# A tile's border: the finished sums are copied out before, not after, the next tile's first slot pair

## The chip, the cores and the metric

The kernel runs on one core of one Trainium2 chip. The metric is the device time of one execution in microseconds (us); the kernel before was timed in three runs, and the median of the three counts. The engines are called TensorE (PE), VectorE (DVE), ScalarE (ACT), GpSimd (POOL) and SyncE (SP), as in the rows of the profile. All arithmetic is in 32-bit floating point.

## The reference

A decoder trunk of two layers over 512 tokens of width 1024. Each layer first mixes tokens (dilated window attention, a diagonal state space model and latent attention side by side) and then retrieves experts. The change touches only the second half. For every token, eight heads pick 16 experts each out of 16384, so 128 in all, and each expert is one row u of a first table and one row v of a second:

```python
def block(args):
    xt, et, gt = args
    act = jax.nn.gelu(jnp.einsum('td,tkd->tk', xt, u_tab[et]).astype(jnp.float32))
    return jnp.einsum('tk,tkd->td', gt * act, v_tab[et].astype(jnp.float32))
```

Here `xt` is the normed activation, `et` the picked experts and `gt` their softmax weights. The result, times a gate, is added to the residual.

## The kernel before, in words

**Tiles and slots.** 512 tokens make four tiles of 128, and two layers make eight tiles in a row, numbered k = 0 to 7. A tile has 128 slots: slot s brings, for each of its 128 tokens (one per partition), the row pair [u, v] of its s-th expert, 8 KB a token and 1 MB a slot. Slots are worked on in 64 pairs. A border is the point between two tiles; there are seven, numbered by the tile that begins, and the end of the last tile.

**The ring.** POOL issues one gather a slot (L565) into a ring of eight buffers. A gather into a buffer waits until TensorE is done with the slot that stood there eight slots earlier (semaphore `summed`).

**One pair.** VectorE's `pair` waits for the two gathers to land, multiplies the u halves with the activation and sums (L1671, two dot products), and multiplies the two results with the weights (L1674). ScalarE's `pair` makes the gelu of them (L1206, L1209, L1214) and scales a folded identity with each (L1221): that is a diagonal of 64 columns, `DIAG`. TensorE's `pair` multiplies these diagonals with the v halves (L897) and adds into four banks of PSUM, banks 0 to 3, over all 64 pairs of the tile. The first pair of a tile starts the sums anew, so the old ones must be out by then.

**The border.** When all 128 slots of a tile are summed, ScalarE copies banks 0 and 1 (`sides`, L1226) and VectorE banks 2 and 3 (`sides`, L1678) into the SBUF buffer `SIDES`. Both wait for `summed` to reach the tile's last slot. TensorE waits for both copies ahead of the first pair of the next tile, and after that pair adds the two halves of the sums into banks 6 and 7 (`fold_sides`, L910). VectorE's `finish` (L1686, L1687) multiplies these with the gate and adds the residual; it stands behind pair 2 of the new tile, and SyncE's store of the result and its load of a later tile's input wait for it.

**The order of the work.** Each engine runs one list of instructions in order. The lists are written by loops over tiles and pairs, and between two pairs `feed.upto(step)` lets out pieces of background work that are due by then. The background of tile k+1 (projections, attention, output projection, routing) runs beside the pairs of tile k; the routing of a tile's later heads is still running on VectorE in the first pairs of the same tile. `PHASE[k]`, the step of a tile's first pair, is 64 k. The background due just before a border comes ahead of pair 0 of the new tile, and that due with pair 0 comes after it:

```python
feed.upto(PHASE[k] - 1)
for i in range(PAIRS):
    pair(k, i)
    if k > 0 and i == 0:
        sides(k - 1)
```

On both engines the copy thus stands behind pair 0 of the new tile. After the last tile `sides` is called once more, outside the loop.

Of the kernel before, what the change touches and what calls it, by code (L numbers as in the profile page):

```python
# [150 lines left out]
def lots_of(j):  # L151

    ends = list(itertools.accumulate(GROUPS_OF[j]))
    return [(e - n, e) for e, n in zip(ends, GROUPS_OF[j])]


def lots_before(j):

    return sum(len(g) for g in GROUPS_OF[:j])
# [68 lines left out]
def build(nc, a, out):  # L228
    outer = ExitStack()
    with outer:  # L230
# [694 lines left out]
        def act_program(act):  # L925
# [276 lines left out]
            def pair(k, i):  # L1202
                m = PAIRS * k + i
                b = m % ((RING + 1) // 2)
                act.wait_ge(dotted, 2 * m + 2)
                act.activation(SQY[:, b, :], Y[:, b, :], ACT.Square, scale=GELU_S / GELU_T).then_inc(squared, 1)  # L1206
                act.wait_ge(squared, m + 1)
                for q in range(2):
                    th = link.mark(act.activation(TH[:, b, q:q + 1], SQY[:, b, q:q + 1], ACT.Tanh,  # L1209
                                                  scale=Y[:, b, q:q + 1], bias=Y[:, b, q:q + 1]))  # L1210
                act.wait_ge(gated, m + 1)
                act.wait_ge(act_step, th)
                for q in range(2):
                    w = link.mark(act.activation(W[:, b, q:q + 1], TH[:, b, q:q + 1], ACT.Identity,  # L1214
                                                 scale=G[:, b, q:q + 1], bias=G[:, b, q:q + 1]))
                act.wait_ge(act_step, w)
                for q in range(2):
                    n = 2 * m + q
                    if n >= DIAGS:
                        act.wait_ge(summed, n - DIAGS + 1)  # L1220
                    act.activation(DIAG[:, n % DIAGS, :], fold[:, :], ACT.Copy, scale=W[:, b, q:q + 1])\  # L1221
                        .then_inc(diag_in, 1)

            def sides(k):
                act.wait_ge(summed, SLOTS * (k + 1))
                act.activation(SIDES[:, 0, :, :], PS[:, 0:2, :], ACT.Copy).then_inc(sides_a, 1)  # L1226
# [4 lines left out]
            for k in range(TILES):  # L1231
                feed.upto(PHASE[k] - 1)
                for i in range(PAIRS):
                    pair(k, i)
                    if k > 0 and i == 0:
                        sides(k - 1)
                    feed.upto(PHASE[k] + i)
            sides(TILES - 1)

        def dve_program(dve):  # L1240
# [421 lines left out]
            def pair(k, i):  # L1662
                m = PAIRS * k + i
                b = m % ((RING + 1) // 2)
                assert batched >= lots_before(k) + 1 + max(
                    g for g, (h0, _) in enumerate(lots_of(k)) if TOPK * h0 <= 2 * i + 1)
                for q in range(2):
                    n = 2 * m + q
                    dve.wait_ge(ring_in[n % RING], 16 * (n // RING + 1))
                    row = ring[n % RING][:, 0:D]  # L1670
                    dve.scalar_tensor_tensor(row, row, GELU_T, H2[:, k % 2, :], ALU.mult, ALU.mult,  # L1671
                                             accum_out=Y[:, b, q:q + 1]).then_inc(dotted, 1)
                dve.wait_ge(dotted, 2 * m + 2)
                dve.tensor_tensor(G[:, b, :], Y[:, b, :], GATE[:, k % 2, 2 * i:2 * i + 2], ALU.mult).then_inc(gated, 1)  # L1674

            def sides(k):
                dve.wait_ge(summed, SLOTS * (k + 1))
                dve.tensor_copy(SIDES[:, 1, :, :], PS[:, 2:4, :]).then_inc(sides_d, 1)  # L1678

            def finish(k):  # L1680
                dve.wait_ge(folded, k + 1)
                if k >= 1:
                    dve.wait_ge(xf_out, 16 * k)
                dve.wait_ge(ad_out, ada_done(k // T, 5))
                sums = PS[:, 6:8, :]
                link(dve.tensor_tensor(sums, sums, MOD[:, 3, :].rearrange("p (b c) -> p b c", b=2), ALU.mult))  # L1686
                dve.tensor_tensor(HM[:, :].rearrange("p (b c) -> p b c", b=2),  # L1687
                                  XM[:, k % 2, :].rearrange("p (b c) -> p b c", b=2), sums, ALU.add).then_inc(x_done, 1)
# [3 lines left out]
            for k in range(TILES):  # L1692
                feed.upto(PHASE[k] - 1)
                for i in range(PAIRS):
                    pair(k, i)
                    if k > 0 and i == 0:
                        sides(k - 1)
                    if k > 0 and i == 2:
                        finish(k - 1)
                    feed.upto(PHASE[k] + i)  # L1700
# [3 lines left out]
        with nc.Block() as block:  # L1704
            @block.sync
            def _(sp):
                sp_program(sp)

            @block.gpsimd
            def _(pool):  # L1710
                pool_program(pool)

            @block.tensor
            def _(pe):
                pe_program(pe)

            @block.scalar
            def _(act):
                act_program(act)

            @block.vector
            def _(dve):
                dve_program(dve)
# [73 lines left out]
```

## Time and profile before

| what | value |
|---|---|
| three runs | 3295.83, 3296.18, 3300.63 us; median 3296.18 |
| profiled execution | span 3298.0 us, the only time that the page gives for it |
| TensorE busy | 2373.4 us (72%) |
| VectorE busy | 2303.5 us (70%) |
| ScalarE busy | 1451.2 us (44%) |
| POOL busy | 1131.4 us (34%) |
| data moved | 1316.02 MB, mean 399 GB/s; the gathers are 79.2% of the 16 transfer engines' span |

The span runs from the first to the last instruction of one profiled execution. Busy shares are averages over stretches with different limits; what a change at the borders is worth is read at the borders.

### The profile page before, as it was taken

The page shows a single profiled execution, that of the slowest core. Times are in us where ns is not written, and L with a number is a line of the kernel's source. Part 1 is how long each engine was busy: PE and PEld are TensorE (multiplying, and loading weights), DVE is VectorE, ACT ScalarE, POOL GpSimd, SP SyncE. Part 2 cuts the span into 40 slices and gives each one's busy share as a digit, 9 for nine tenths or more (in the row PEclk, how much of TensorE's full clock was granted, in tenths as well). Part 3 has the DMA queues.
Part 4 walks back from the last instruction along what each step waited for, and adds up shares of the span by engine and source line. Part 5 has one row for each costly group of instructions (what it writes and reads, how often), then busy time and mean ns, then how long its engine had stood idle before and what let it go on. Part 6 is the DMA issues. An engine that isn't in the chain of part 4 may idle for free.

```text
span 3298.0 us, 45379 instructions
## 1 busy us (share of the span) xinstructions
PE 2373.4 (72%) x15412; PEld 1174.7 (36%) x15412; DVE 2303.5 (70%) x6374; ACT 1451.2 (44%) x4685; POOL 1131.4 (34%) x1028
## 2 busy tenths in 40 slices
PE   7667777677785778767777677867778588865555
PEld 5453334243351434323334233423334143431111
DVE  5278746887669875788357985688766886678554
ACT  2324443345534465344443445434553445434443
POOL 0013333333433333333233333333343333334443
PEclk9878889788986988878888788888898798887777
DMA  8569999999999999999999999999999999999998
GB/s 313 213 244 397 415 420 419 406 410 419 420 418 395 415 405 387 418 411 419 419 417 418 393 418 420 419 407 408 418 421 418 407 410 418 420 416 385 421 421 343
DMA packets 202141, 1316.02 MB, mean 399 GB/s; under 512 B 23901, under 2 KB 38157, under 8 KB 48822
## 3 DMA queue, kind: packets, MB, share of 16 engines
q0 software_dynamic: 147456, 1073.81, 79.2%
q1 hardware_dynamic: 54454, 239.32, 18.2%
q8 instruction: 122, 2.00, 0.2%
q14 instruction: 109, 0.89, 0.1%
HBM read 1308.83 MB, written 6.51 MB: 399 GB/s over the span
## 4 chain that ended last, share of the span: by engine, by line
DMA 35%; PE 24%; DVE 23%; ACT 6%; issue 4%; POOL 3%; ACTq 0%; SPq 0%; POOLq 0%; DVEq 0%
DMA ringbuf<-in_p_uv,IDX 32%; PE PS L897 12%; DVE ringbuf L1671 11%; PE PS L836 3%; POOL ringbuf L565 3%; PE PS L684 2%; DMA WB<-in_p_wi 2%; ACT v_th L1209 2%; PE PS L864 2%; ACT DIAG L1221 1%; DVE I L1564 1%; ACT v_w L1214 1%; PE PS L643 1%; PE PS L599 1%; DVE T L1562 1%
## 5 line engine op out<-in xcount | busy, mean ns | idle before, releaser
L565 POOL DMA_INDIRECT ringbuf<-in_p_uv,IDX x1024 | 1131.2, 1105 | 2140.3 <-PE PS L897 1762.8
L897 PE MATMUL PS<-ringbuf,DIAG 64*64 64x512 f32 x8192 | 1295.4, 760 | 754.3 <-ACT DIAG L1221 730.8
L1671 DVE SCALAR_TENSOR_TENSOR ringbuf<-ringbuf,H 128x1024 f32<-128x1024 f32 x1024 | 1236.0, 1222 | 623.7 <-DMA ringbuf<-in_p_uv,IDX 620.7
L897 PEld LDWEIGHTS PS<-ringbuf,DIAG 64*64 64x64 f32 x8192 | 311.7, 158 | 1458.2 <-ACT DIAG L1221 998.0
L1206 ACT ACTIVATE v_sq<-v_y 128x2 f32<-128x2 f32 x512 | 104.2, 203 | 1413.2 <-DVE ringbuf L1671 1412.8
L1214 ACT ACTIVATE v_w<-v_th,v_g 128x1 f32<-128x1 f32 x1024 | 340.6, 379 | 48.0 <-ACT v_th L1209 0.4
L1209 ACT ACTIVATE v_th<-v_sq,v_y 128x1 f32<-128x1 f32 x1024 | 340.5, 380 | 17.2
L1221 ACT ACTIVATE DIAG<-fold,v_w 128x64 f32<-128x64 f32 x1024 | 300.3, 340 | 16.6
L864 PEld LDWEIGHTS PS<-HT,WB 128*128 128x128 f32 x1856 | 224.1, 201 | 65.3 <-issue 60.8
L864 PE MATMUL PS<-HT,WB 128*128 128x128 f32 x1856 | 234.9, 287 | 0.3 <-DMA WB<-in_p_wq 0.3
L684 PE MATMUL PS<-WB,HT 128*128 128x256 f32 (+2 forms) x816 | 179.6, 376 | 48.0 <-DMA WB<-in_p_wi 44.7
L684 PEld LDWEIGHTS PS<-WB,HT 128*128 128x128 f32 x816 | 148.2, 199 | 103.3 <-DMA WB<-in_p_wi 68.0
L1501 DVE CUSTOM_DVE_ANT_0 PB<-PS,BM 128x128 f32<-128x128 f32 (+3 forms) x96 | 47.0, 491 | 144.2 <-PE PS L759 120.4
L1674 DVE TENSOR_TENSOR v_g<-v_y,GATE 128x2 f32<-128x2 f32 x512 | 82.3, 161 | 17.8
L1562 DVE MAX8 T<-SC 128x8 f32<-128x128 f32 x256 | 74.0, 289 | 18.1 <-ACT SC L1161 13.7
L1671 DVE DVE_READ_ACCUMULATOR ringbuf<-ringbuf,H 128x1 f32 x1024 | 83.9, 82 | 0.0
L1113 ACT ACTIVATE PT<-PS 128x128 f32<-128x128 f32 (+3 forms) x96 | 40.6, 423 | 84.2 <-PE PS L767 84.1
L1564 DVE FIND_INDEX8 I<-T,SC 128x8 uint32<-128x128 f32 x256 | 72.9, 285 | 0.0
L1122 ACT ACTIVATE PB<-PB,NMX 128x128 f32<-128x128 f32 (+3 forms) x96 | 53.1, 553 | 43.1 <-DVE NMX L1501 43.0
L836 PE MATMUL PS<-KEEP,HT 128*128 128x256 f32 x256 | 61.5, 395 | 3.7 <-ACT HT L1148 3.7
L599 PE MATMUL PS<-WB,CBC 128*32 128x256 f32 x512 | 40.9, 444 | 26.3 <-issue 26.3
L836 PE MATMUL PS<-WB,HT 128*128 128x256 f32 x256 | 59.2, 385 | 0.0
(277 smaller groups left out, 2317.6 us busy)
## 6 DMA issues: line engine op xcount, KB each, us to landing
WB<-in_p_wq SPq DMA_DIRECT2D x58, 1024.0 KB, 12.2
WB<-in_p_wi SPq DMA_DIRECT2D x37, 1024.0 KB, 9.5
WB<-in_p_ada SPq DMA_DIRECT2D x36, 1024.0 KB, 10.0
WB<-in_p_wo SPq DMA_DIRECT2D x16, 1024.0 KB, 9.5
ringbuf<-in_p_uv,IDX POOLq DMA_INDIRECT x1024, 12.8
WF<-in_p_ada SPq DMA_DIRECT2D x12, 1024.0 KB, 8.6
WB<-in_p_wi SPq DMA_DIRECT2D x14, 768.0 KB, 9.1
SKT<-in_p_sk SPq DMA_DIRECT2D x64, 128.0 KB, 8.5
```

The lines of the kernel that those rows point to most:

```text
L565: pool.indirect_dma_start(out=ring[n % RING], out_offset=None, in_=table, in_offset=bass.IndirectOffsetOnAxis(ap=IDX[:, k % 2, s:s + 1], a ...
L684: last = pe.matmul(PS[:, 4 + i % 2, 0:w], HT[:, k, :], weights(n)[:, k * w:(k + 1) * w], start=(k == 0), stop=(k == KD - 1))
L836: last = pe.matmul(PS[:, 6 + i % 2, 0:WIDE], HT[:, k, :], wt[:, k * WIDE:(k + 1) * WIDE], start=(k == 0), stop=(k == KD - 1))
L864: last = pe.matmul(PS[:, 4 + i % 2, h * P:(h + 1) * P], weights(n)[:, k * WIDE + h * P:k * WIDE + (h + 1) * P], HT[:, k, :], start=(k == 0 ...
L897: mm = pe.matmul(PS[half:half + HALF, 2 * c + r, :], DIAG[r * HALF:(r + 1) * HALF, (n + q) % DIAGS, :], row[r * HALF:(r + 1) * HALF, D + c ...
L1206: act.activation(SQY[:, b, :], Y[:, b, :], ACT.Square, scale=GELU_S / GELU_T).then_inc(squared, 1)
L1209: th = link.mark(act.activation(TH[:, b, q:q + 1], SQY[:, b, q:q + 1], ACT.Tanh, scale=Y[:, b, q:q + 1], bias=Y[:, b, q:q + 1]))
L1214: w = link.mark(act.activation(W[:, b, q:q + 1], TH[:, b, q:q + 1], ACT.Identity, scale=G[:, b, q:q + 1], bias=G[:, b, q:q + 1]))
L1221: act.activation(DIAG[:, n % DIAGS, :], fold[:, :], ACT.Copy, scale=W[:, b, q:q + 1])\
L1562: step(dve.max(tops[:, part], values))
L1564: step(dve.max_index(places[:, part], tops[:, part], values))
L1671: dve.scalar_tensor_tensor(row, row, GELU_T, H2[:, k % 2, :], ALU.mult, ALU.mult, accum_out=Y[:, b, q:q + 1]).then_inc(dotted, 1)
```

## The change

On ScalarE and on VectorE the call of `sides` moves ahead of the call of `pair` in the loop, so that at each of the seven borders the copy stands ahead of the new tile's first pair, and behind the background that is due before the border. TensorE's list, POOL's and SyncE's are the same, and so are all instructions, waits and semaphores. In the first part of the diff the loop is ScalarE's, in the second VectorE's.

```diff
--- before.py
+++ after.py
@@ -1231,9 +1231,9 @@
             for k in range(TILES):
                 feed.upto(PHASE[k] - 1)
                 for i in range(PAIRS):
-                    pair(k, i)
                     if k > 0 and i == 0:
                         sides(k - 1)
+                    pair(k, i)
                     feed.upto(PHASE[k] + i)
             sides(TILES - 1)
 
@@ -1692,9 +1692,9 @@
             for k in range(TILES):
                 feed.upto(PHASE[k] - 1)
                 for i in range(PAIRS):
-                    pair(k, i)
                     if k > 0 and i == 0:
                         sides(k - 1)
+                    pair(k, i)
                     if k > 0 and i == 2:
                         finish(k - 1)
                     feed.upto(PHASE[k] + i)
```

## Rows read from the trace of the kernel before

**Rows 1.** Page of the profile: span, busy tenths of the transfer engines in 40 slices

```profile
span 3298.0 us, 45379 instructions
...
DMA  8569999999999999999999999999999999999998
```

**Rows 2.** Waits, whole span: engine line, waited for: us in total, times, longest

```profile
DVE ringbuf L1671 <- DMA ringbuf<-in_p_uv,IDX: 620.7, 483, 4.3
...
PE PS L897 <- ACT SIDES L1226: 22.2, 7, 3.7
```

**Rows 3.** Chain that ended last, 2560:2600 us, border 6: start, us, what

```profile
2585.58 0.59 ACT DIAG L1221 x2
...
2586.21 3.58 PE PS L897 x16
2589.82 1.22 DVE SIDES L1678
2591.04 0.21 DVE T L1562
```

**Rows 4.** Waits of VectorE in 2520:2589, 2590:2672 and 1407:1484 us, in turn

```profile
DVE ringbuf L1671 <- DMA ringbuf<-in_p_uv,IDX: 15.5, 10, 3.2
...
DVE ringbuf L1671 <- DMA ringbuf<-in_p_uv,IDX: 0.9, 1, 0.9
...
DVE ringbuf L1671 <- DMA ringbuf<-in_p_uv,IDX: 5.5, 3, 3.3
```

**Rows 5.** Timeline, VectorE, border 3: start, us, engine, line, operation, tiles, shapes, count

```profile
1405.11 1.22 DVE L1671 SCALAR_TENSOR_TENSOR ringbuf<-ringbuf,H 128x1024 f32<-128x1024 f32 x1
...
1407.59 1.22 DVE L1678 COPY SIDES<-PS 128x1024 f32<-128x1024 f32 x1
1408.73 0.28 DVE L1562 MAX8 T<-SC 128x8 f32<-128x128 f32 x1
...
1412.15 1.21 DVE L1671 SCALAR_TENSOR_TENSOR ringbuf<-ringbuf,H 128x1024 f32<-128x1024 f32 x1
```

**Rows 6.** Timeline, TensorE, border 3 (in brackets: idle before, who ended it)

```profile
1404.36 2.70 PE L897 MATMUL PS<-ringbuf,DIAG 64*64 64x512 f32 x16 [2.65 <-ACT DIAG L1221]
1410.76 3.69 PE L897 MATMUL PS<-ringbuf,DIAG 64*64 64x512 f32 x16 [3.69 <-ACT SIDES L1226]
...
1416.87 1.95 PE L897 MATMUL PS<-ringbuf,DIAG 64*64 64x512 f32 x16
```

**Rows 7.** Timeline, VectorE, copies at borders 1, 2, 4 and 7

```profile
636.22 1.22 DVE L1678 COPY SIDES<-PS 128x1024 f32<-128x1024 f32 x1
...
1016.79 1.22 DVE L1678 COPY SIDES<-PS 128x1024 f32<-128x1024 f32 x1 [0.21 <-PE PS L897]
...
1820.92 1.22 DVE L1678 COPY SIDES<-PS 128x1024 f32<-128x1024 f32 x1
...
2965.73 1.22 DVE L1678 COPY SIDES<-PS 128x1024 f32<-128x1024 f32 x1 [0.29 <-PE PS L897]
```

**Rows 8.** Timeline, TensorE, last pair before borders 1, 4 and 7

```profile
632.97 2.72 PE L897 MATMUL PS<-ringbuf,DIAG 64*64 64x512 f32 x16 [2.62 <-ACT DIAG L1221]
...
1817.69 3.02 PE L897 MATMUL PS<-ringbuf,DIAG 64*64 64x512 f32 x16 [2.63 <-ACT DIAG L1221]
...
2962.13 3.50 PE L897 MATMUL PS<-ringbuf,DIAG 64*64 64x512 f32 x16 [4.29 <-ACT DIAG L1221]
```

**Rows 9.** Timeline, ScalarE, border 3, its copy

```profile
1409.70 1.00 ACT L1226 ACTIVATE SIDES<-PS 128x1024 f32<-128x1024 f32 x1
```

**Rows 10.** Timeline, POOL, border 3, the gather into pair 0's first slot

```profile
1415.04 0.94 POOL L565 DMA_INDIRECT ringbuf<-in_p_uv,IDX  x1 [5.51 <-PE PS L897]
```

**Rows 11.** Windows at border 3: stretch, us, busy us (instructions) by engine, PEclk, DMA share, GB/s

```profile
1407.00:1415.00 8.00, 4.31 (x22) 1.09 (x20) 7.62 (x28) 3.45 (x10) 1.91 (x2) 0.50 1.01 420
1415.00:1417.00 2.00, 2.00 (x12) 0.51 (x12) 1.86 (x9) 1.70 (x6) 1.65 (x2) 0.84 0.91 324
1417.00:1425.00 8.00, 4.45 (x32) 0.90 (x31) 7.83 (x17) 3.04 (x11) 2.84 (x4) 0.84 0.97 383
```

## The prediction

> **What bounds the kernel now.** I read the page first. The span is 3298.0 us and the transfer engines are 90% busy or more in nearly every slice of it [rows 1]. So for most of the time the kernel is bound by bringing in table rows, and a change can only cost or gain where these engines run dry, or where something else sets the pace for a while. Next the waits, to see whether the borders are such a place. VectorE waits 620.7 us in total for rows of the ring to land, and TensorE waits 22.2 us, seven times, for ScalarE's copy at a border: 3.17 us a border [rows 2].
>
> The chain of waits across border 6 (tile 5 to tile 6, near 2590 us) tells more. ScalarE scales the last two diagonals of the old tile, TensorE works on them until 2589.79, VectorE's copy follows at once at 2589.82, and from there the chain stays on VectorE [rows 3]. The new tile's first two dot products do not stand on that chain: VectorE did them just before, while TensorE was still finishing. They are hidden there, and this is what the change is about.
>
> Then the waits of VectorE by stretch. In the 69 us before border 6 it waited for landing rows ten times, 15.5 us in all; in the 82 us after that border only once, 0.9 us [rows 4]. So after a border VectorE sets the pace, since it still routes the new tile's later heads between the pairs, and it has no idle time in which a delay could go. Before a border the transfers set the pace.
>
> **The change, part by part.** One call moves on VectorE and one on ScalarE, at seven borders (the copies after the last tile stay where they are). No instruction, transfer or semaphore is added or removed. Each copy needs the finished sums of the old tile, and each engine works strictly in order, so what changes is what stands behind that wait.
>
> VectorE, border 3. Before: the two dot products and the small product of pair 0 start at 1405.11 and the next instruction, the copy, at 1407.59, so pair 0 occupies VectorE for 2.48 us; the copy holds it for 1.14 us, until the next instruction at 1408.73 [rows 5]. TensorE's last matmuls of the old tile end at 1404.36 + 2.70 = 1407.06 [rows 6]. Where the copy really waits for them it starts about 0.09 us after their end (border 6: 2589.79 in the chain as against 2589.82; I take 0.09 from 2962.13 + 3.50 = 2965.63 and the copy at 2965.73) [rows 3, 7, 8]. After the change VectorE arrives at the copy at 1405.11, idles until 1407.15, copies until 1408.29, and does pair 0 until 1410.77. It was done with both at 1408.73. Cost at border 3: 2.04 us.
>
> The same for the others. Where the copy waited for TensorE already, it starts no sooner, and pair 0 comes behind it in full: 2.48 us. That is so at borders 2, 5, 6 and 7 (the first and the last of these four stand in the rows) [rows 7]. At border 1 TensorE ended at 632.97 + 2.72 = 635.69 and the copy began at 636.22, so it moves up by 0.44 us and the cost is 2.04; at border 4, 1817.69 + 3.02 = 1820.71 and 1820.92, the copy moves up by 0.12 and the cost is 2.36 [rows 7, 8]. Sum: 4 x 2.48 + 2.36 + 2 x 2.04 = 16.4 us.
>
> ScalarE. Its copy came after the new pair's diagonals, at 1409.70, and took 1.00 us [rows 9]; TensorE's first matmuls of the new tile waited for that copy [rows 6]. Now the copy comes first and runs beside VectorE's, off the path. What is late next is the new pair itself: TensorE's gap no longer ends with a copy, but with the diagonals, whose dot products have only just begun. From the first dot product of pair 1 (1412.15) to its first matmul (1416.87) there are 4.72 us [rows 5, 6]. So the gap becomes 0.09 + 1.14 + 4.72 = 5.95 us in place of 3.17, 2.78 us more, or 19.5 us over seven borders. Pair 0's two ring slots come free that much later.
>
> Queues behind the waiting copy. On VectorE: pair 0, then the routing of the current tile, then later pairs and the residual at pair 2; ScalarE, TensorE and POOL wait for these in turn. On ScalarE: pair 0's activations, which have nothing to do before the dot products anyway. On TensorE: the matmuls of the new pair and behind them those that add the halves of the sums (L910); they come later by the same 2.8 us, and the residual on VectorE that reads their result shifts by 2.0 to 2.5 us too, so no new wait there. On POOL: the gather into the slot of pair 0 had waited 5.51 us for TensorE and was issued at 1415.04 [rows 10]; it now comes 2.8 us later. SyncE's queue is not moved past anything; its loads after the border hang on that residual and shift with it.
>
> Is there cover on the transfer side? In the 8 us after TensorE's end at border 3 the engines still run at 420 GB/s on gathers issued earlier. In the next 2 us they fall to 324, and the 8 us after that hold 383 [rows 11]. So the gathers in flight are used up just as the next one arrives, and a gather that comes 2 us later leaves the engines empty for about as long. The bytes that remain are the same. From both sides, then: 16.4 us by VectorE's order, 19.5 us by the release of the slots, and 0 at the least if the transfers had spare time. I take 16.4, since VectorE is the engine with no idle time behind the border, and keep the ends for the range.
>
> TensorE's clock. In the 8 us after border 3 the granted clock is 0.50, the 1.2 GHz level, and pair 0's matmuls take 3.69 us after an idle time of 3.69 us; pair 1's take 1.95 us, soon after [rows 6, 11]. The Trainium skill, page "TensorE: Matmul & The Clock Gate", section "HAM oscillation — how this bites in real kernels", says that idle stretches between bursts of matmuls send the engine back to its lower clock, so that each next burst starts slow. By that rule the longer gap speaks against the change beyond what I count; by the rows pair 0 is slow already, and the sum stays as it is; what the rule could add at pair 1 is priced with the second rival.
>
> **Result of the sum.** 3298.0 + 16.4 = 3314.4 us for the profiled execution's span. The page gives no other time for that execution; its span is 1.8 us above the median of the three runs (3296.18) and inside their spread. On the median: 3312.6 us, +0.5%.
>
> **The rivals.**
> - *Hidden by the transfers.* If the ring (eight rows) holds enough landed rows, and the transfers make up for the hole, the delay is swallowed by a later wait for landing rows. For it: border 3, where the 77 us after the border hold three such waits of 5.5 us in all, one of 3.3 us, more than the 2.04 us lost there [rows 4]. Against it: at border 6 the only wait is 0.9 us, and a wait for a transfer does not shrink when the transfer itself was issued late. Cost 0 to 5 us (two borders in full): 3296 to 3301.
> - *TensorE's longer gap costs more than VectorE's order.* The slots' release decides, 19.5 us, 3315.7; and if the lower clock also catches pair 1, which would then take 3.69 in place of 1.95, that is 1.74 us x 7 = 12.2 us on top: 3327.9. For it: the gap nearly doubles. Against it: a slow pair delays only gathers, and VectorE does not wait for rows right after a border. Between 3316 and 3328.
> - *Faster: the copies end TensorE's gap sooner.* If the two copies, and no longer the new pair, are what TensorE waits for, its gap falls from 3.17 us to 0.09 + 1.14 and some issue time, 1.3 us: 7 x 1.87 = 13.1 us saved, 3283.1. This decides only where the new pair's diagonals are ready when VectorE's copy ends. The rows put 4.72 us between the first dot product and the matmul, and the dot products now begin after the copy, so I hold it nearly excluded.
>
> **How the numbers follow.** Forecast as worked out 0.78 (its own range 3307 to 3319, from 2 us less at two borders up to the release bound with some spread); hidden by the transfers 0.11; more than VectorE's order 0.08; faster 0.03. A measurement of this kernel can tell about 0.2%, 6.6 us, from no change. Faster by more than that is the third rival alone, 0.03; within it the first rival, 0.11; slower the rest, 0.86. The range for 8 times in 10 is 3301 to 3323: it leaves out most of the hidden case, the upper part of the clock case and the faster one, some 0.18. The predicted time is the forecast's, 3312.6.
>
> **What would show it.** In the chain across a border, the order should be TensorE's last matmuls, VectorE's copy, then the two dot products of pair 0 (2.3 us) now on the chain, then the rest of VectorE's work. VectorE should show an idle time of 2.0 to 3 us before each of seven copies, released by TensorE (what it loses there, plus the 0.2 to 0.3 us it waited already [rows 7]). TensorE's wait at the borders should be put down to diagonals, not to ScalarE's copy, and be near 5.9 us each. The rate of transfer should fall below 324 GB/s some 8 to 12 us behind a border. I am wrong if VectorE's idle time before the copies is there and the span has not grown, or if rows land late behind the borders and VectorE waits for them more than now.

## The result, and the profile after

The changed kernel took 3319.84 us in the median (3314.39 to 3322.64), the kernel before 3297.43 us beside it: the ratio is 1.0063, with an interval of 1.0049 to 1.0077. Measured again later it was 1.0052 (1.0039 to 1.0065). So the change costs 17 to 21 us. The profiled execution has a span of 3319.7 us, 21.7 more than that of before.

First the waits of the whole span (engine and line, waited for: us in total, times, longest).

```profile
DVE ringbuf L1671 <- DMA ringbuf<-in_p_uv,IDX: 643.7, 496, 4.6
...
ACT SIDES L1226 <- PE PS L897: 28.6, 8, 3.8
DVE SIDES L1678 <- PE PS L897: 24.5, 8, 4.2
```

TensorE's wait for ScalarE's copy [rows 2] is gone from the list. Both copies now wait for TensorE at all eight ends of a tile. VectorE's 24.5 us contain 4.2 us at the end of the last tile, as before, so the seven borders hold 20.3 us. The first row is 23.0 us above [rows 2], but not because of the borders: in the first 60 us behind the seven of them VectorE waits 4.9 us for rows, against 5.5 before. Later in a tile it waits longer for rows, and 17.9 us less at a step of the background (L1501). The kernel with ScalarE's order alone, below, has the same shift (13.6 us more for rows, 14.0 us less there) and loses no time. Now the chain across border 6, to be read against [rows 3] (start, us, what).

```profile
2601.69 0.59 ACT DIAG L1221 x2
2602.28 0.04 issue
2602.33 3.76 PE PS L897 x16
2606.09 0.02 issue
2606.11 1.22 DVE SIDES L1678
2607.33 2.30 DVE ringbuf L1671 x4
2609.63 0.02 issue
2609.66 0.16 DVE v_g L1674
2609.82 0.22 DVE T L1562
```

The two dot products of pair 0 (2.30 us with their read-outs) now stand on the chain, between the copy and the routing. The timeline of VectorE at border 3 shows the same with the idle time, against [rows 5] (in brackets: idle before, and who ended it).

```profile
1415.31 1.22 DVE L1678 COPY SIDES<-PS 128x1024 f32<-128x1024 f32 x1 [2.96 <-PE PS L897]
1416.45 1.22 DVE L1671 SCALAR_TENSOR_TENSOR ringbuf<-ringbuf,H 128x1024 f32<-128x1024 f32 x1
...
1418.94 0.29 DVE L1562 MAX8 T<-SC 128x8 f32<-128x128 f32 x1
...
1422.36 1.21 DVE L1671 SCALAR_TENSOR_TENSOR ringbuf<-ringbuf,H 128x1024 f32<-128x1024 f32 x1
```

VectorE sat idle for 2.96 us ahead of the copy, where before it did pair 0. TensorE at the same border, against [rows 6]:

```profile
1411.53 3.69 PE L897 MATMUL PS<-ringbuf,DIAG 64*64 64x512 f32 x16 [4.35 <-ACT DIAG L1221]
1421.28 3.69 PE L897 MATMUL PS<-ringbuf,DIAG 64*64 64x512 f32 x16 [6.06 <-ACT DIAG L1221]
...
1427.73 1.95 PE L897 MATMUL PS<-ringbuf,DIAG 64*64 64x512 f32 x16
```

TensorE's gap, its idle time between the last matmul of a tile and the first of the next, is 6.06 us, ended by the diagonals and no longer by a copy; it was 3.69. The gather into pair 0's slot waited 7.08 us for TensorE in place of 5.51, and comes 10.3 us behind TensorE's last matmul in place of 8.0 [rows 6, 10]:

```profile
1425.56 0.94 POOL L565 DMA_INDIRECT ringbuf<-in_p_uv,IDX  x1 [7.08 <-PE PS L897]
```

And the windows behind border 3 (stretch, us, busy us by engine, granted clock, share and GB/s of the transfers), against [rows 11]:

```profile
1415.00:1423.00 8.00, 1.94 (x12) 0.61 (x12) 7.38 (x23) 3.14 (x8) 2.68 (x2) 0.50 1.02 424
1423.00:1425.00 2.00, 2.00 (x14) 0.38 (x8) 1.97 (x7) 0.22 (x2) 0.00 (x0) 0.50 0.52 217
1425.00:1433.00 8.00, 6.10 (x40) 1.70 (x40) 7.76 (x20) 4.02 (x13) 3.75 (x4) 0.88 0.78 276
```

For 8 us the transfers run on at 424 GB/s from gathers issued earlier. Then they fall to 217 (324 before) and 276 (383 before): the gathers come later, and there is a hole.

I use this hole as an account for all kernels, with 420 GB/s, the rate of the full stretch in [rows 11], as the full rate. From the windows behind the seven borders I sum (420 - GB/s) / 420 x length, the time by which the transfers fall short, once over the first 30 us and once over 30 to 80 us after TensorE's last matmul of a tile. One border as an example, border 6 of the changed kernel:

```profile
2606.00:2613.00 7.00, 0.94 (x9) 0.37 (x10) 6.58 (x22) 3.14 (x8) 2.69 (x2) 0.50 0.98 379
2613.00:2618.00 5.00, 5.00 (x22) 1.28 (x16) 4.79 (x17) 2.12 (x7) 1.67 (x2) 0.50 0.34 105
2618.00:2626.00 8.00, 4.65 (x36) 1.03 (x32) 7.83 (x17) 3.05 (x11) 3.23 (x4) 0.99 0.93 365
2626.00:2636.00 10.00, 5.50 (x32) 1.31 (x32) 9.52 (x38) 3.96 (x14) 3.31 (x3) 0.62 1.01 390
2636.00:2686.00 50.00, 36.33 (x226) 18.22 (x222) 47.05 (x146) 24.30 (x77) 19.94 (x18) 0.81 0.98 400
```

The second row alone is (420 - 105) / 420 x 5 = 3.75 us. The table has the sums of one profiled execution each (added up from sums rounded to 0.1 us), TensorE's mean gap at the seven borders, and the measured ratio to the kernel before.

| kernel | gap us | short 0 to 30 | short 30 to 80 | sum, against before | ratio, interval | ratio in us |
|---|---|---|---|---|---|---|
| before | 3.2 | 16.3 | 14.0 | 30.3 | | |
| changed | 6.1 | 37.0 | 12.9 | +19.6 | 1.0063 (1.0049 to 1.0077) | +21 |
| changed, again | 6.1 | 33.8 | 11.7 | +15.2 | 1.0052 (1.0039 to 1.0065) | +17 |
| ScalarE only | 3.5 | 15.1 | 15.7 | +0.5 | 0.9996 (0.9986 to 1.0006) | -1 |
| VectorE only | 6.9 | 38.8 | 5.1 | +13.6 | 1.0051 (1.0036 to 1.0066) | +17 |
| wait filled | 6.9 | 37.5 | 8.6 | +15.8 | 1.0053 (1.0036 to 1.0069) | +17 |
| copies on ScalarE | 3.9 | 24.2 | 7.0 | +0.9 | 1.0011 (1.0002 to 1.0019) | +4 |
| VectorE's copy later | 7.1 | 39.6 | 11.2 | +20.5 | 1.0062 (1.0049 to 1.0075) | +20 |
| the same, again | 7.0 | 39.2 | 8.2 | +17.1 | 1.0053 (1.0038 to 1.0069) | +17 |
| release alone | 7.3 | 40.9 | 2.0 | +12.6 | 1.0040 (1.0027 to 1.0054) | +13 |
| VectorE busy | 3.1 | 28.2 | 14.9 | +12.8 | 1.0040 (1.0027 to 1.0053) | +13 |
| both later | 7.4 | 39.3 | 10.7 | +19.7 | 1.0047 (1.0032 to 1.0062) | +15 |
| half first | 2.2 | 14.0 | 16.5 | +0.2 | 1.0001 (0.9992 to 1.0010) | 0 |
| both sooner | 3.5 | 12.3 | 15.4 | -2.6 | 0.9990 (0.9979 to 1.0000) | -3 |

The account, which is of one execution, and the measured time, a ratio of medians, agree within 5 us in every line. Against the span of the very execution that it was read from the account is off by up to 6.2 us (the changed kernel again: span 21.4 us longer, account 15.2), and two executions of the same kernel differ by 3.4 and 4.4 us. So differences of 2 or 3 us between sums of this table say nothing by themselves. Gaps, and other sums over seven borders below, are added up from the timelines' rows.

### The profile page after: what moved, and what is told of

It reads as the page before. It is cut to its first block, busy times and chain, and to the rows that moved or that the text cites. A ratio compares the mean times of both kernels' runs of the same rounds, so it can differ in the third digit from the quotient of the medians.

```text
span 3319.7 us, 45379 instructions
## 1 busy us (share of the span) xinstructions
PE 2369.8 (71%) x15412; PEld 1174.3 (35%) x15412; DVE 2303.9 (69%) x6374; ACT 1450.0 (44%) x4685; POOL 1145.1 (34%) x1028
## 3 DMA queue, kind: packets, MB, share of 16 engines
q1 hardware_dynamic: 54454, 239.32, 18.1%
## 4 chain that ended last, share of the span: by engine, by line
DMA 35%; DVE 24%; PE 22%; ACT 6%; issue 4%; POOL 3%; ACTq 0%; POOLq 0%; DVEq 0%
DMA ringbuf<-in_p_uv,IDX 33%; PE PS L897 12%; DVE ringbuf L1671 12%; POOL ringbuf L565 3%; PE PS L836 3%; PE PS L684 2%; PE PS L864 2%; DMA WB<-in_p_wi 2%; ACT v_th L1209 2%; ACT DIAG L1221 1%; ACT v_w L1214 1%; DVE I L1564 1%; PE PS L643 1%; DVE T L1562 1%; PE PS L599 1%
## 5 line engine op out<-in xcount | busy, mean ns | idle before, releaser
L565 POOL DMA_INDIRECT ringbuf<-in_p_uv,IDX x1024 | 1144.9, 1118 | 2148.4 <-PE PS L897 1764.2
L1501 DVE CUSTOM_DVE_ANT_0 PB<-PS,BM 128x128 f32<-128x128 f32 (+3 forms) x96 | 47.0, 490 | 126.3 <-PE PS L759 109.7
L1674 DVE TENSOR_TENSOR v_g<-v_y,GATE 128x2 f32<-128x2 f32 x512 | 82.4, 161 | 17.7
L1562 DVE MAX8 T<-SC 128x8 f32<-128x128 f32 x256 | 74.0, 289 | 18.1 <-ACT SC L1161 13.7
## 6 DMA issues: line engine op xcount, KB each, us to landing
ringbuf<-in_p_uv,IDX POOLq DMA_INDIRECT x1024, 12.6
```

Source lines behind the costliest of these rows:

```text
L565: pool.indirect_dma_start(out=ring[n % RING], out_offset=None, in_=table, in_offset=bass.IndirectOffsetOnAxis(ap=IDX[:, k % 2, s:s + 1], a ...
L1562: step(dve.max(tops[:, part], values))
```

## The experiments

The theory of the prediction (A) was that VectorE's lost time decides. Its rival (B, later C) was that the late release of the ring's slots decides. A third (D), made on the way, is that both lead to the same hole.

**ScalarE only.** The kernel before, with the first part of the diff alone.

```diff
-                    pair(k, i)
                     if k > 0 and i == 0:
                         sides(k - 1)
+                    pair(k, i)
                     feed.upto(PHASE[k] + i)
```

> ScalarE's copy ahead of pair 0, VectorE's order as before. Theory A (the time is lost on VectorE, which waits idle for TensorE's last matmuls while pair 0's dot products stand behind the copy): VectorE does as before, so no change, within 3 us of before. Theory B (the time is lost because TensorE's gap at the border is longer, so that ring slots come free later): ScalarE's copy ends about 1.1 us after TensorE's last matmuls and pair 0's activations come behind it, TensorE's gap goes from 3.2 to about 3.7 us, 7 x 0.5 = 3 to 4 us slower.

Measured 0.9996: ScalarE's part costs nothing that shows. The gap rose only to 3.5 us, since ScalarE's copy and activations merely changed places.

**VectorE only.** The kernel before, with the second part of the diff alone.

```diff
-                    pair(k, i)
                     if k > 0 and i == 0:
                         sides(k - 1)
+                    pair(k, i)
                     if k > 0 and i == 2:
```

> VectorE's copy ahead of pair 0, ScalarE's order as before (its copy behind pair 0's activations). Theory A: VectorE as in the changed kernel, so the whole loss, 19 us slower than before. Theory B: TensorE now waits for pair 0's diagonals and for ScalarE's copy behind them, gap about 7.0 us in place of 3.2, 7 x 3.8 = 27 us slower than before, 7 us slower than the changed kernel.

Measured 1.0051, not distinguishable from the changed kernel. So the cost is VectorE's part. The gap grew to 6.9 us, and the extra 7 us that B asked for that did not show; B's size fell here.

**Wait filled.** The changed kernel, but VectorE does its due background ahead of the copy.

```diff
                     if k > 0 and i == 0:
+                        feed.upto(PHASE[k])
                         sides(k - 1)
                     pair(k, i)
```

> The changed order on both engines, but VectorE first does the background work that is due with pair 0 (about 3.3 us of routing), then its copy, then pair 0. Theory A: that work fills the wait of 2.8 to 3 us, VectorE loses nothing, so the time goes back to that of before, within 4 us. Theory B: pair 0's dot products start even later, TensorE's gap is about 7 us, 27 us slower than before.

Theory A failed here: measured 1.0053. VectorE's timeline at border 6 has the copy without any idle time before it,

```profile
2599.55 1.20 DVE L1678 COPY SIDES<-PS 128x1024 f32<-128x1024 f32 x1
2600.67 1.21 DVE L1671 SCALAR_TENSOR_TENSOR ringbuf<-ringbuf,H 128x1024 f32<-128x1024 f32 x1
```

and TensorE's there a gap of 7.10 us:

```profile
2605.50 3.69 PE L897 MATMUL PS<-ringbuf,DIAG 64*64 64x512 f32 x16 [7.10 <-ACT DIAG L1221]
```

VectorE did not lose its time at the copy any more; the kernel was as slow all the same. The loss had moved: VectorE now waits 7.5 us for the residual's input (L1686) at the seven borders, where it did not wait before, and 18.1 us for landing rows in the first 60 us behind them, against 5.5 before. B's direction was right here, its 27 us was not.

**Copies on ScalarE.** The order of before; ScalarE copies all four banks.

```diff
 # ScalarE, sides
                 act.activation(SIDES[:, 0, :, :], PS[:, 0:2, :], ACT.Copy).then_inc(sides_a, 1)
+                act.activation(SIDES[:, 1, :, :], PS[:, 2:4, :], ACT.Copy).then_inc(sides_d, 1)
...
 # VectorE, sides
-                dve.wait_ge(summed, SLOTS * (k + 1))
-                dve.tensor_copy(SIDES[:, 1, :, :], PS[:, 2:4, :]).then_inc(sides_d, 1)
+                pass
```

> Order of before, but ScalarE copies all four banks (two copies of 1.0 us) and VectorE none. Theory A: VectorE is rid of 1.14 us a border and of the 1.3 us in all that its copies waited, 7 x 1.14 + 1.3 = 9 us faster than before (0.28%). Theory B: TensorE's gap grows by the second copy, 7 x 1.0 = 7 us slower than before.

Measured 1.0011: both theories missed. In the account the hole of the first 30 us grew by 7.9 us, as B said, and the shortage of the next 50 us fell by 7.0. That fall is not shown to be VectorE's gain: in the kernel with the release alone, below, it is 12.0, and VectorE gains nothing there. What is shown is that VectorE's waits for rows in the first 60 us behind the borders rose from 5.5 to 16.4 us, so that what it won at the copies was given back in waits for rows. A part of the 4 us lies outside the borders. The copies after the last tile are both ScalarE's too, and from TensorE's last matmul to the end of L910 there it took 5.8 us in this execution, 3.4 before (TensorE's last rows, this kernel's, then those of before):

```profile
3286.38 3.69 PE L897 MATMUL PS<-ringbuf,DIAG 64*64 64x512 f32 x16 [1.95 <-ACT DIAG L1221]
3292.20 3.68 PE L910 MATMUL PS<-SIDES,fold 128*64 128x512 f32 x8 [2.13 <-issue]
```

```profile
3287.12 1.95 PE L897 MATMUL PS<-ringbuf,DIAG 64*64 64x512 f32 x16 [1.67 <-ACT DIAG L1221]
3290.49 1.94 PE L910 MATMUL PS<-SIDES,fold 128*64 128x512 f32 x8 [1.42 <-ACT SIDES L1226]
```

Of these 2.5 us, 0.7 are the longer wait for the copies and 1.7 the longer matmuls. From here on I took the two theories as chains that meet in the gathers (D).

**VectorE's copy later.** The order of before, but VectorE's copy behind pair 1.

```diff
                     pair(k, i)
-                    if k > 0 and i == 0:
+                    if k > 0 and i == 1:
                         sides(k - 1)
```

> Order of before on ScalarE; VectorE's copy one pair later, behind pair 1 instead of pair 0, so VectorE never waits for TensorE and loses nothing, but TensorE's gap at the border grows to about 7 us and pair 0's slots come free that much later. Theory A (VectorE's lost time alone): no change, 0 to 2 us faster. Theory C (the transfers run dry behind the border for as long as TensorE's first pair frees its slots later): the hole in the transfers 7 to 12 us behind the border triples as in the changed kernel, 13 to 18 us slower.

Measured 1.0062, somewhat over what C expected, and A's "no change" failed. The hole 7 to 12 us behind the border did triple: 20.8 us in the seven borders, against 6.7 before. The waits of this kernel, TensorE's first, then VectorE's:

```profile
PE PS L897 <- DVE SIDES L1678: 49.6, 7, 7.7
```

```profile
DVE PS L1686 <- PE PS L910: 12.1, 8, 2.1
```

The second row takes something from the first: 2.1 us of it are at the end of the last tile, as before, but 10.0 us at the seven borders are new. VectorE's residual waits for the halves that TensorE adds behind pair 0, so this kernel delays VectorE as well. Its waits for rows in the first 60 us behind the borders rose too, from 5.5 to 16.4 us. It was run again beside a later one:

> The kernel with VectorE's copy behind pair 1, again, beside the one with both delays: 0.62% slower than before, as measured, by all theories; what counts is the difference between the two, 13 us if delays add, under 5 us by theory D.

Measured 1.0053; what the run beside it showed stands with that one below.

**VectorE busy.** The order of before, and two useless sums behind each of the seven copies.

```diff
+        SINK = place("SINK", [P, 2])
...
                 dve.tensor_copy(SIDES[:, 1, :, :], PS[:, 2:4, :]).then_inc(sides_d, 1)
+                if k < TILES - 1:
+                    for i in range(2):
+                        dve.tensor_reduce(SINK[:, i:i + 1], H2[:, (k + 1) % 2, :], AX.X, ALU.add)
```

> Order of before, and behind each of the seven copies VectorE sums one 128x1024 buffer twice into a sink that nobody reads, about 2.3 us in which it does nothing useful; TensorE's gap at the border and the release of pair 0's slots stay as they are. Theory A: VectorE has no idle time behind a border, so 7 x 2.3 = 16 us slower. Theory C: the first hole in the transfers does not grow, later slots come free 2.3 us later and part of that is absorbed, under 8 us slower.

Measured 1.0040, +13 us. VectorE's timeline at border 6 shows the sums with 2.33 us:

```profile
2600.87 1.22 DVE L1679 COPY SIDES<-PS 128x1024 f32<-128x1024 f32 x1 [0.24 <-PE PS L898]
2602.01 2.33 DVE L1682 TENSOR_REDUCE SINK<-H 128x1 f32<-128x1024 f32 x2
```

TensorE's gap stayed at 3.1 us. So time lost on VectorE alone is enough: 13 of the 16 us that were put in came out. The hole moved back: 12 to 20 us behind the border the transfers are short 18.5 us in the seven borders, against 7.2 before, and 7 to 12 us behind it 5.8 against 6.7. C's "under 8 us" was wrong.

**The changed kernel again**, beside the three others of that session.

> The changed kernel once more, on the same chip as the three beside it. All theories: 16 to 22 us slower than before (0.5 to 0.7%). TensorE's last pair before a border, which VectorE now waits for, should take between 2.0 and 3.7 us by the clock it is granted; if it is shorter on the whole than in the first trace (25.4 us for seven), VectorE's wait is shorter by the same amount.

Measured 1.0052. TensorE's last pair before a border took 24.1 us for the seven, against 25.4 in the first trace and 22.6 before; VectorE waited 18.8 us ahead of its copies, against 20.3. The one fell by 1.3 us and the other by 1.5, together as expected.

**Half first.** The order of before; TensorE begins pair 0 with the banks that VectorE copies.

```diff
-                if k > 0 and i == 0:
-                    pe.wait_ge(sides_a, k)
+                early = k > 0 and i == 0
+                if early:
                     pe.wait_ge(sides_d, k)
                 pe.wait_ge(diag_in, n + 2)
-                for c in range(2):
+                for c in (1, 0) if early else (0, 1):
+                    if early and c == 0:
+                        pe.wait_ge(sides_a, k)
...
-                        if c == 1:
+                        if c == (0 if early else 1):
                             mm.then_inc(summed, 1)
```

> Order of before on VectorE and ScalarE; in the first pair behind a border TensorE does the matmuls into banks 2 and 3 first and waits for VectorE's copy alone before them, and for ScalarE's copy only before those into banks 0 and 1. The gap falls from 3.2 to about 2.3 us and pair 0 ends up to 0.9 us sooner. Theory A: no change, within 2 us. Theory C: 7 x 0.9, some 4 to 6 us faster than before (0.12 to 0.18%).

Measured 1.0001. The gap did fall, by 0.9 us on the mean, but the 4 to 6 us that C expected did not come. In the account the first hole is 2.3 us less and the shortage from 30 to 80 us 2.5 more, both too small to be told from one execution. A release that was sooner gained nothing by itself.

**Both sooner.** Copies on ScalarE, and TensorE waits for the second copy only ahead of the second half of pair 0.

```diff
 # the kernel with the copies on ScalarE
                 if k > 0 and i == 0:
                     pe.wait_ge(sides_a, k)
-                    pe.wait_ge(sides_d, k)
                 pe.wait_ge(diag_in, n + 2)
                 for c in range(2):
+                    if k > 0 and i == 0 and c == 1:
+                        pe.wait_ge(sides_d, k)
```

> ScalarE copies all four banks (VectorE none), and TensorE waits for the first copy ahead of pair 0's matmuls into banks 0 and 1 and for the second only ahead of those into banks 2 and 3. Theory A (VectorE alone): 9 us faster, as was expected of the kernel in which ScalarE copies all. Theory C (release alone): gap about 2.8 us in place of 3.2, 7 x 0.4 = 3 us faster. Theory D (both the order on VectorE and the release of the slots feed the same gathers, and either alone, when later, makes the hole, while either alone, when sooner, gains nothing): VectorE is sooner by 1.1 to 1.6 us a border and the release by 0.4, so 7 x 0.4 to 7 x 1.1, 3 to 8 us faster (0.1 to 0.25%).

Measured 0.9990, with an interval that ends at 1.0000. It has the lowest ratio of all, at the lower edge of what D and C expected, and whether it beats the kernel before is not settled. So it is not shown that being sooner on both chains pays. The gap did not fall in this execution (3.5 us on the mean); A's 9 us did not come.

**Both later.** The useless sums and VectorE's copy behind pair 1 together.

```diff
 # the kernel with the useless sums
-                    if k > 0 and i == 0:
+                    if k > 0 and i == 1:
                         sides(k - 1)
```

> The two delays that each made the kernel slower alone, put together: VectorE's copy behind pair 1 (0.62% slower alone) and the 2.3 us of useless sums behind that copy (0.40% slower alone). If the two add (two separate losses): 1.0%, 33 us slower than before. Theory D (two ways to the same hole in the transfers, which counts once, the longer delay deciding): 0.6 to 0.75%, 20 to 25 us slower.

Measured 1.0047, and 1.0053 for the kernel with the later copy alone beside it. The delays do not add: 1.0% lies far outside the interval. D's own range, 0.6 to 0.75%, was too high as well. The residual's wait at the borders, 10.0 us and 11.4 us in the two executions of the later copy, is gone here, because the sums stand in its place. So the fair comparison is with the release alone (next) and with VectorE busy, neither of which has that wait: 13 us each, and 15 us together.

**Release alone.** VectorE's copy behind pair 1, and the residual behind pair 4, so that it no longer waits.

```diff
 # the kernel with VectorE's copy behind pair 1
-                    if k > 0 and i == 2:
+                    if k > 0 and i == 4:
                         finish(k - 1)
```

> The kernel with VectorE's copy behind pair 1, and the residual (L1686, L1687) behind pair 4 instead of pair 2. There VectorE had waited about 1.4 us a border for the added halves of the sums, 10 us in all, so its loss was not the late release of the slots alone; that wait should now be gone. What is left is the release alone, TensorE's gap of 7 us. Theory A (VectorE's lost time is what counts, the late slots cost nothing by themselves): back to the time of before, within 5 us. Theory C and D (late slots alone are enough): 10 to 18 us slower, with new waits of VectorE for landing rows 20 to 60 us behind a border.

Measured 1.0040, +13 us. VectorE's waits in this kernel:

```profile
DVE ringbuf L1671 <- DMA ringbuf<-in_p_uv,IDX: 652.9, 496, 4.3
...
DVE PS L1686 <- PE PS L910: 2.1, 1, 2.1
```

The residual's wait at the borders is gone. Waits for landing rows ahead of the dot products, in the first 60 us behind the seven borders, sum to 18.9 us in this trace, to 5.5 in that of before and to 4.9 in that of the changed kernel. Border 1 as an example: before there is no such wait in these 60 us, here it is one of 3.2 us (window 639.7 to 699.7 us):

```profile
DVE ringbuf L1671 <- DMA ringbuf<-in_p_uv,IDX: 3.2, 1, 3.2
```

The difference, 13.4 us, is near the measured loss, 13 us in the median; the span of this one execution is 18.2 us above that of before. Slots that come free late are enough by themselves, and the loss then shows as VectorE waiting for rows.

## Why the prediction was right, point by point

**Direction and chain: right; the size owes something to luck.** It named slower, 3312.6 in 3301 to 3323; 3319.8 was measured. The chain has the order that it described, the copies wait 2.8 to 3.0 us at each border, released by TensorE, and TensorE's gap is ended by the diagonals, at 6.06 us where 5.95 was worked out. The transfers fall to 217 GB/s behind the 8 us, under the 324 that it named. ScalarE's part is off the path, as said. But 3319.8 lies just above the forecast's own range, 3307 to 3319, and inside that of the second rival, 3316 to 3328; the ratio of the second measurement, put on the 3296.18 us that the forecast started from, gives 3313.3, inside the first and outside the second. So the time alone does not choose between 16.4 and 19.5 us. What the prediction had wrong is that one of the two decides.

**The term that was mis-sized is VectorE's wait.** The sum had 16.4 us lost there, which with the 1.3 us that the copies had waited before makes 17.7 us of waiting; measured were 20.3 in the first trace and 18.8 in the second. The sum took the length of TensorE's last pair from the trace of before, 22.6 us for the seven borders (three of them in [rows 6, 8]: 2.70, 2.72 and 3.02 us). In the changed kernel they took 25.4, each of them 3.5 to 3.7. These are the same sixteen matmuls; how long they take goes with the granted clock while they run (last section), and differs from one execution to the next: 21.6 us in the trace with ScalarE's order alone, 24.1 in the changed kernel's second one. While pair 0 stood ahead of the copy, it covered a pair that ran slow; now VectorE waits for the end of that pair, whatever its length.

**The choice between the two bounds was not one between two.** The prediction took 16.4 by VectorE's order rather than 19.5 by the slots' release, because VectorE has no idle time behind a border. The runs show that either is enough alone: 13 us for each (VectorE busy, release alone), and that they do not add (both later). A row can be gathered only when VectorE and then TensorE are through with the slot, so both delays reach the same gathers and the hole counts once: that reading fits all runs, but the ring's size, which it turns on, was not varied. In the changed kernel VectorE is the one that shows it; it has no more waits for rows behind the borders than before (4.9 us against 5.5).

**"No new wait" at the residual: right for the change, not for its neighbours.** In the changed kernel VectorE comes to the residual late itself. Where VectorE was on time and TensorE late (wait filled, VectorE's copy later), that wait appeared, with 7.5 and 10.0 us at the seven borders. The gather into pair 0's first slot came 2.4 us later at border 3, not 2.8: that figure was taken from the mean gap of 3.17, and border 3 had 3.69.

**The rivals.** "Hidden by the transfers" failed: the transfers run dry 8 us behind a border, and at border 3 VectorE's later waits for rows did not shrink by what was lost (4.9 us as against 5.5). "TensorE's longer gap" was right in its first half, as the release alone shows, and in its second not: the clock cost nothing at pair 1, which took 1.95 us at all seven borders, before and after. It came in at another place, the last pair of the old tile. "Faster" failed as argued. What it hoped for, a shorter gap, was built in another way (half first) and gained nothing either.

**What stays open.** How much of the slower last pair is due to the change and how much to the execution is not shown; the profiles (25.4 and 24.1 us for the changed kernel, 25.0 with VectorE's part alone, 22.6 before, 20.6 to 24.3 in the other kernels) lean one way and are too few. The 4 us between the two measurements of the changed kernel are inside their intervals.

## What to carry to other kernels

When an engine that works in order must wait for a result, put the independent work that is ready ahead of the wait: here 2.5 us of dot products were free ahead of a copy and cost about that much a border behind it, seven times. Where a ring feeds the kernel, look at what frees its slots. Here a delay on VectorE and one of the release each made a hole in the transfers, the two together cost hardly more than one, and a gain on one of the two alone was worth nothing that shows. Before you believe a sum over one engine, take that loss away and see whether the time comes back; in this kernel it did not.

## What the runs showed of the hardware

The last pair of a tile, the same sixteen matmuls in every kernel, took from 1.95 to 3.69 us, and its length goes with the granted clock of the stretch. At the seven borders of the fourteen traces every pair of 3.69 us had a granted clock of 0.50, the 1.2 GHz level, and every one of 1.95 us a clock of 1.00, the 2.4 GHz level; the others lie between in both. Three cases at border 3: before, changed, and ScalarE's order alone (stretch of the pair; the granted clock is the third number from the end).

```profile
1404.36:1407.06 2.70, 2.70 (x16) 0.51 (x16) 2.60 (x8) 0.00 (x0) 0.00 (x0) 0.70 1.00 416
1411.53:1415.22 3.69, 3.69 (x16) 0.79 (x16) 0.73 (x5) 0.00 (x0) 0.00 (x0) 0.50 1.02 424
1403.99:1405.94 1.95, 1.95 (x16) 0.51 (x16) 1.85 (x8) 0.00 (x0) 0.00 (x0) 1.00 1.03 429
```

The idle time just ahead does not settle it: 2.65 us ahead of the first [rows 6], 4.35 us ahead of the second (first row of TensorE's timeline above), 2.65 us again ahead of the third (TensorE's timeline of that kernel),

```profile
1403.99 1.95 PE L897 MATMUL PS<-ringbuf,DIAG 64*64 64x512 f32 x16 [2.65 <-ACT DIAG L1221]
```

and 2.66 us ahead of another pair of 3.69 us, in the changed kernel at border 6. A slow last pair is invisible while something else covers it, and becomes time when an engine waits for its end.
